# Hybrid Mamba-2/GLA block with a 32-expert layer: residual held in the output banks, tokens gathered from fp32 rows, router woven into w_out's end, biases inside the expert loop, last expert written out

## The diff under test

- The residual `x` is copied into banks 4 to 7 ahead of `w_out` (opened by four bf16 matmuls of zeros), and `w_out`, the experts' `combine` and the final norm all work in these banks.
- The mixer's six row norms are formed in one 6x256 tile, its square root and reciprocal are taken there, and six bf16 matmuls spread it to the banks.
- VectorE takes all first halves of the low parts; GpSimd no longer takes six of them.
- `xw = h * ffn_norm_w` without the row factor is transposed while `w_out` ends; the row factor goes into the logits and into `pick`. The gather reads `xw` as fp32, two matmuls for each 128 features in place of six bf16 ones. Nine bridging matmuls go away.
- `b_down` is added for each expert in bank 2 (`down_bias`), the first chunk of the next expert stands at the end of the loop body, the 32nd expert is written out behind the loop, with the last `combine` ahead of the load of `most`.
- The final norm squares in the banks and multiplies by the weight first and by the row factor last.

```diff
-            def mean_reciprocal(i):
-                bank = bk[(2, 3, 0)[i]][:, :]
-                dve.wait_ge(ms_a, i + 1)
-                v.reciprocal(bank, bank).then_inc(rec_v, 1)
+            def reciprocal_parts():
+                dve.wait_ge(ms_a, 1)
+                link(v.reciprocal(rms, rms))
+                stack_parts(rms_parts, rms, rms_rest, rms_mid, 6).then_inc(rec_v, 1)
...
+            def turn_rows(i):
+                t, half = i // 2, i % 2
+                pe.wait_ge(hw_v, i + 1)
+                for j in range(4):
+                    c = (4 * half + j) * P
+                    last = tr(bk[i][:, j * P:(j + 1) * P], xw[:, t, c:c + P], ident[:, :])
+                last.then_inc(xt_t, 1)
...
-            for i in range(BRIDGE):
-                mm(bk[0][:, 0:PACK], ident[:, :], minmask[:, :], start=True, stop=True)
...
+            turn_rows(1)
+            turn_rows(2)
             pe.wait_ge(router_in, 32)
+            logits(0, 0)
+            turn_rows(3)
+            logits(0, 1)
+            logits(1, 0)
+            logits(1, 1).then_inc(lg_t, 1)
...
-            def gather(ks):
+            def gather(ks, bank=3):
                 for k in ks:
                     for t in range(2):
-                        for i in range(3):
-                            last = mm(bk[3][:, k * SLOTS:(k + 1) * SLOTS], feature_rows(parts[:, i, t, :], k), pick[:, t, :],
-                                      start=(t == 0 and i == 0), stop=(t == 1 and i == 2))
+                        last = mm(bk[bank][:, k * SLOTS:(k + 1) * SLOTS], feature_rows(xw[:, t, :], k), pick[:, t, :],
+                                  start=(t == 0), stop=(t == 1))
                 return last
...
+            def down_bias():
+                for half in range(2):
+                    last = mm(bk[2][half * SLOTS:(half + 1) * SLOTS, :], esel[NE * half:NE * (half + 1), :],
+                              bdn[NE * half:NE * (half + 1), :], start=True, stop=False, skip_group_check=True)
+                last.then_inc(db_t, 1)
...
+            def one_expert(e, p, final):
+                pe.wait_ge(xg_rest, e + (p * NE + 1))
+                gate_up_chunk(e, p, 1)
+                pe.wait_ge(ys_a, e + (p * (NE + 1) + 1))
+                combine()
+                gate_up_chunk(e, p, 2)
...
+                pe.wait_ge(gt_a, e + (p * NE + 1))
+                down_bias()
...
+                if not final:
+                    pe.wait_ge(esel_v, e + (p * NE + 2))
+                    gate_up_bias()
+                    pe.wait_ge(xg_a, e + (p * NE + 2))
+                    gate_up_chunk(e + 1, p, 0)
+
+            def sweep(p):
+                pe.wait_ge(late_in, 4 * 16)
+                pe.wait_ge(esel_v, p * NE + 1)
+                gate_up_bias()
+                pe.wait_ge(pick_v, p * NE + 1)
+                gather(range(2), 2).then_inc(first_t, 1)
+                pe.wait_ge(table_v, 1)
+                gather(range(2, 4))
+                pe.wait_ge(xg_a, p * NE + 1)
+                gate_up_chunk(0, p, 0)
+                gather(range(4, KC)).then_inc(gath_t, 1)
+                with pe.Fori(0, NE - 1) as e:
+                    one_expert(e, p, False)
+                one_expert(NE - 1, p, True)
+                pe.wait_ge(ys_a, p * (NE + 1) + NE + 1)
+                combine((comb0_t, done_t))
+
+            sweep(0)
+            more_sweeps(pe, most_chosen(pe), sweep)
```

More of the change, by code:

```diff
@@ L717, in gla_out, with mean_squares @@
                 last.then_inc(o_t, 1)
-            def mean_squares(which):
+            def mean_squares():
                 pe.wait_ge(o_a, 8)
                 pe.wait_ge(consts, ALL_CONSTS)
-                for i in which:
-                    b, half = RSTD_AT[i]
+                for i in range(6):
                     if i < 2:
@@ L728, in mean_squares, with spread_rstd @@
                         pe.wait_ge(sqp_v, i - 1)
-                    mm(bk[b][:, half * SEQ:(half + 1) * SEQ], ones[:, :], sq[:, i, :] if i < 2 else gla_sq[:, i - 2, :],
-                       start=True, stop=True).then_inc(msq_t, 1)
+                    last = mm(bk[2][0:6, 0:SEQ], one_col[:, 5 - i:11 - i], sq[:, i, :] if i < 2 else gla_sq[:, i - 2, :],
+                              start=(i == 0), stop=(i == 5))
+                last.then_inc(msq_t, 1)
+            def spread_rstd(which):
+                pe.wait_ge(rec_v, 1)
+                for i in which:
+                    b, half = RSTD_AT[i]
+                    mm(bk[b][:, half * SEQ:(half + 1) * SEQ], rms_sel[:, i:i + 1].broadcast_to([80, P]), rms_parts,
+                       start=True, stop=True).then_inc(rstd_t, 1)
             for n in range(FIRST, NPJ):
@@ L735, in _ @@
                 t0 = 0 if n < QQ or KK <= n < ZZ else META
[L736 to L740, removed]
+                for half, low in ((0, wl_v), (1, wl_g)):
+                    pe.wait_ge(low, m + 1)
                     for k in range(4):
@@ L768, in _, with logits @@
                 if n == GG + 1:
-                    mean_squares(range(4))
-            bank_free(NPJ)
-            mean_squares((4, 5))
+                    mean_squares()
+                    for i in range(4):
+                        mm(bk[4 + i][:, :], zeros_b[:, 0:P], zeros_b[:, :], start=True, stop=False,
+                           skip_group_check=True).then_inc(zero_t, 1)
+                if n == GG + 4:
+                    spread_rstd(range(4))
+            bank_free(NPJ)
+            spread_rstd((4, 5))
+            for i in range(4):
+                pe.wait_ge(x_set, i + 1)
+            def turn_rows(i):
[5 more added lines that the diff above has]
+                last.then_inc(xt_t, 1)
+            def logits(t, part):
+                pe.wait_ge(*(((xt_v, 1), (xt_a, 1)), ((xt_v, 2), (xt_v, 3)))[t][part])
+                for k in range(4 * part, 4 * part + 4):
+                    last = mm(bk[0][:, t * NE:(t + 1) * NE], xnT[:, k, t * P:(t + 1) * P], wr[:, k, :],
+                              start=(k == 0), stop=(k == KC - 1))
+                return last
             for k in range(16):
@@ L780, in _ @@
                 for i, (half, t) in enumerate(order):
-                    pe.wait_ge(*((wl_v, first_lows(n)), (wl_g, pool_lows(n, 1)))[half])
+                    if k == 15 and i == 3:
+                        turn_rows(0)
+                    pe.wait_ge((wl_v, wl_g)[half], n - FIRST + 1)
                     cols, toks = slice(half * 512, (half + 1) * 512), slice(t * P, (t + 1) * P)
@@ L814, in _ @@
+            logits(0, 1)
+            logits(1, 0)
+            logits(1, 1).then_inc(lg_t, 1)
             for i in range(3):
-                mm(bk[3][:, 0:PACK], ident[:, :], minmask[:, :], start=True, stop=True)
+                mm(bk[1][:, 0:PACK], ident[:, :], minmask[:, :], start=True, stop=True)
             pe.wait_ge(sel_v, 1)
             pe.wait_ge(before_g, 2)
-            mm(bk[1][:, 0:NE], before[:, :], chosen[:, 0, :], start=True, stop=True)
-            mm(bk[1][:, NE:2 * NE], ones[:, :], chosen[:, 0, :], start=True, stop=False)
@@ L821, in _ @@
[L821 to L839, removed]
-                                  start=True, stop=False, skip_group_check=True)
-                last.then_inc(pg_t, 1)
@@ L843, in gather @@
-            def gather(ks):
+            mm(bk[3][:, 0:NE], before, chosen[:, 0, :], start=True, stop=True)
+            mm(bk[3][:, NE:2 * NE], ones_b[:, :], chosen[:, 0, :], start=True, stop=False)
+            mm(bk[3][:, NE:2 * NE], before, chosen[:, 1, :], start=False, stop=True)
+            mm(bk[3][:, 2 * NE:3 * NE], ones_b[:, :], chosen[:, 0, :], start=True, stop=False)
+            mm(bk[3][:, 2 * NE:3 * NE], ones_b[:, :], chosen[:, 1, :], start=False, stop=True).then_inc(rank_t, 1)
+            def gather(ks, bank=3):
@@ L850, in gather, with combine @@
                 return last
-            def combine(marks=((), ())):
+            def combine(marks=()):
                 for t in range(2):
@@ L858, in combine @@
                                   start=False, stop=False, skip_group_check=True)
-                    for mark in marks[t]:
-                        last.then_inc(mark, 1)
+                    if marks:
+                        last.then_inc(marks[t], 1)
             def gate_up(k, w, up):
@@ new lines, in gate_up_bias @@
+            def gate_up_bias():
+                for up in range(2):
+                    for half in range(2):
+                        mm(bk[up][half * SLOTS:(half + 1) * SLOTS, :], esel[NE * up:NE * (up + 1), :],
+                           bgu[NE * up:NE * (up + 1), half * 512:(half + 1) * 512],
+                           start=True, stop=False, skip_group_check=True)
+            def down_bias():
+                for half in range(2):
+                    last = mm(bk[2][half * SLOTS:(half + 1) * SLOTS, :], esel[NE * half:NE * (half + 1), :],
```

(243 more changed lines are left out.)

335 lines of the change are left out of this document (114 added, 221 removed).

## The program it belongs to

```python
u = rms_norm(h, mix_norm_w)                     # h: 272 x 1024
z, xbc, dt, q, k, v, g, a = split(u @ w_in)
y_ssd = rms_norm(ssd(xbc, dt) * silu(z))        # two groups of 512 features
y_gla = rms_norm(gla(q, k, v, a)) * silu(g)     # four heads of 256 features
h = (h + concat(y_ssd, y_gla) @ w_out)[16:]     # 256 x 1024
t = rms_norm(h, ffn_norm_w)
gates, experts = softmax(top_4(t @ w_router + b_router))
for each token and each of its 4 experts e:     # 32 experts
    gate, up = split(t @ w_gate_up[e] + b_gate_up[e])
    gate, up = min(gate, 7), clip(up, -7, 7)
    y_e = ((up + 1) * gate * sigmoid(1.702 * gate)) @ w_down[e] + b_down[e]
out = rms_norm(h + sum(gates_e * y_e), final_norm_w)
```

## The kernel as it stood

| | before |
|---|---|
| median of 3 runs | 1239.45 us (1238.87 to 1240.14) |
| the profiled execution: its own time / its span | 1240.11 us / 1238.2 us |
| TensorE busy, mean granted clock | 1123.2 us (91%), 0.988 |
| HBM read | 438.21 MB, 355 GB/s over the span |
| chain of waits, by engine | DMA 54%, PE 34%, DVE 6%, issue 3% |
| last matmul of w_out ends | about 275.5 us |
| first chunk of the first expert done | 301.8 us |
| last matmul of the last expert ends | 1221.4 us |
| TensorE idle from 212 to 230 us | 5.3 us |
| VectorE's reciprocal of one 128x512 bank, three in the program | 3.36 us |

### Its profile

One profiled execution on the slowest core, in us unless ns is written; L12 is line 12 of the kernel. 1 busy time (PEld: TensorE's weight loads), 2 busy tenths in 40 slices (PEclk: granted clock), 3 DMA queues, 4 the chain that ended last, 5 costly groups with the idle time before them and its releaser, 6 DMA issues.

```text
span 1238.2 us, 17945 instructions
## 1 busy us (share of the span) xinstructions
PE 1123.2 (91%) x7189; PEld 534.6 (43%) x7189; DVE 361.9 (29%) x842; ACT 229.2 (19%) x436; POOL 110.5 (9%) x102
## 2 busy tenths in 40 slices
PE   5879989899999999999989999999999999999995
PEld 5879869675333333333333333333333333333332
DVE  5877775764121111111111111111111111111112
ACT  4654446442010000000000000000000000000002
POOL 3533223550000000000000000000000000000000
PEclk9989999999999999999999999999999999999998
DMA  9324433446999999999999999999999999999993
GB/s 292 128 99 138 137 119 117 164 177 272 423 429 428 428 431 425 431 428 428 430 426 431 428 428 430 426 431 428 428 430 426 431 428 428 430 426 431 428 428 139
DMA packets 46320, 439.65 MB, mean 355 GB/s; under 512 B 7074, under 2 KB 7156, under 8 KB 21716
## 3 DMA queue, kind: packets, MB, share of 16 engines
q1 hardware_dynamic: 46016, 438.70, 85.4%
q0 software_dynamic: 144, 0.52, 0.1%
q10 hardware_dynamic: 132, 0.04, 0.0%
HBM read 438.21 MB, written 1.05 MB: 355 GB/s over the span
## 4 chain that ended last, share of the span: by engine, by line
DMA 54%; PE 34%; DVE 6%; issue 3%; ACT 2%; POOL 0%; SPq 0%; ACTq 0%; DVEq 0%; POOLq 0%
DMA ring<-in_w_gate_up_dram 54%; PE bank L865 14%; PE bank L592 7%; PE bank L594 4%; PE bank L929 3%; PE bank L857 1%; DVE reg_c L1239 1%; ACT wh L944 1%; DVE reg_x L1341 1%; PE bank L715 1%; PE bank L797 1%; PE bank L883 0%; PE bank L848 0%; DVE wl L1201 0%; PE bank L692 0%
## 5 line engine op out<-in xcount | busy, mean ns | idle before, releaser
L865 PE MATMUL bank<-ring,reg_s 128*64 128x512 f32 x2048 | 465.0, 598 | 52.2 <-DMA ring<-in_w_gate_up_dram 49.1
L865 PEld LDWEIGHTS bank<-ring,reg_s 128*64 128x64 f32 x2048 | 136.7, 136 | 376.1 <-issue 235.2
L1555 DVE TENSOR_SCALAR reg_a<-bank 128x512 f32<-128x512 f32 x32 | 22.1, 692 | 724.2 <-PE bank L865 724.2
L929 PE MATMUL bank<-last_slots,reg_s 128*64 128x512 f32 x1024 | 226.8, 595 | 0.0
L929 PEld LDWEIGHTS bank<-last_slots,reg_s 128*64 128x64 f32 x1024 | 70.4, 136 | 133.6 <-issue 118.2
L1132 ACT ACTIVATE reg_a<-reg_a 128x512 f32<-128x512 f32 x32 | 20.1, 629 | 559.7 <-DVE reg_a L1555 559.7
L592 PE MATMUL bank<-uh,wh 128*128 128x272 f32 (+1 forms) x352 | 107.1, 304 | 9.3 <-DVE reg_c L1239 4.7
L944 ACT ACTIVATE reg_s<-bank 128x512 f32<-128x512 f32 (+8 forms) x113 | 55.9, 495 | 319.0 <-PE bank L929 213.8
L594 PE MATMUL bank<-uh,wl 128*128 128x272 f32 (+1 forms) x352 | 102.7, 292 | 0.0
L592 PE MATMUL bank<-ul,wh 128*128 128x272 f32 (+1 forms) x352 | 102.5, 291 | 0.0
L536 POOL TENSOR_TENSOR wl<-ring,wh 128x512 fp32r<-128x512 f32 x60 | 82.5, 1377 | 134.9 <-ACT wh L944 134.9
(11 more groups left out here) (253 smaller groups left out, 751.2 us busy)
## 6 DMA issues: line engine op xcount, KB each, us to landing
ring<-in_w_gate_up_dram SPq DMA_DIRECT2D x128, 2048.0 KB, 25.5
last_slots<-in_w_down_dram SPq DMA_DIRECT2D x64, 2048.0 KB, 24.0
ring<-in_w_in_dram SPq DMA_DIRECT2D x11, 2048.0 KB, 8.0
ring<-in_w_out_dram SPq DMA_DIRECT2D x4, 2048.0 KB, 8.3
reg_x<-in_x_dram SPq DMA_DIRECT2D x2, 512.0 KB, 4.0
reg_x<-in_x_dram SPq DMA_DIRECT2D x1, 1024.0 KB, 11.2
out_dram<-reg_c SPq DMA_DIRECT2D x2, 512.0 KB, 2.6
reg_c<-in_ffn_norm_w_dram SPq DMA_DIRECT2D x1, 512.0 KB, 9.1
```

The source lines that it names most:

```text
L865: last = mm(bk[up][half * SLOTS:(half + 1) * SLOTS, :], xg[:, k, :], w[:, k % 2, up * D + half * 512:up * D + (half + 1) * 512], start=Fal ...
L929: last = mm(bk[2][half * SLOTS:(half + 1) * SLOTS, :], actT[:, j, i - 4, :], w[:, j, half * 512:(half + 1) * 512], start=(i == 4 and j == ...
L1555: v.tensor_scalar(by_hidden_tile(gateS), hidden_rows(bk[0][:, :]), LIMIT, None, ALU.min).then_inc(clip_v, 1)
```

## A guess before measuring

The experts set the end, with TensorE pacing all of them level with the weight stream. 16 - 2 - 4.5 - 5 = 4.5 us more gave 1243.5 us, 8 times in 10 between 1231 and 1255.

## Timing with the edit

Change in run time: -0.16%.

The changed kernel takes 1237.01 us (median of 20 runs, 1234.59 to 1240.85) against 1239.22 us before (20 runs, 1238.12 to 1240.21): a ratio of 0.9984, 95% interval 0.9978 to 0.9990. It is about 2 us faster; 1243.5 us had been forecast. Of the 5.1 us between the two profiled spans, about 3 therefore come from which executions were profiled.

What follows compares the result with a forecast made beforehand.

Steps and rivals of the forecast that it cites:

- the gains outside the experts: Before and after the expert loop: 2 us before w_out, 4.5 in the router and 5 at the end, 11.5 us together.
- TensorE would pace all experts: Expert loop: added TensorE work makes the period about 29.35 us from the start, level with the stream; about 16 us more.
- The gather: Each expert: from 48 bf16 to 32 fp32 records, 1.7 to about 3.65 us, 0.3 of it filling a wait.
- The bias: Each expert: `down_bias` adds 0.9 us, not half of 1.09, as only two array blocks work side by side.
- The router would give 4.5 us: Router: loses the serial norm and nine bridging matmuls, logits stay, the clock may fall; 4.5 us less.
- a fall of the clock: Router: longer narrow work may lower the clock; counted within the 4.5 us gain, with no size of its own.
- The mixer would give 2 us: Before w_out: smaller reciprocals free VectorE and give about 2 of the 5.3 us that TensorE idles.
- The end would give 5 us: After the last matmul: `combine` no longer stands behind 4.4 us of issue, final norm about level; 5 us less.
- The way to the other side: Gather overlaps loads better or bias hides: period 29.1 us, loop costs 8, router gives 7, end at 1233; no separate chance.

## Afterwards

### Why the prediction was wrong

It forecast 1243.5 us, slower than before, and the kernel became about 2 us faster. The main cause of the measured outcome is a trade. In the profiled executions the change gains 24.5 us before the experts and after them (mixer 6.9, router 11.2, end 6.4); within them it gives 19.5 us back, because TensorE's work per expert rises from 26.84 to 29.47 us, and the weights arrive every 29.37 us: TensorE now paces every expert, and the first experts no longer run ahead of the stream. Leaving out the added bias of the down product alone (1.01 us an expert) gave 1219.8 us, and the gather from bf16 alone (1.63 us an expert) gave 1218.7 us: each removes some 17 to 18 us, and neither could remove much more, since the weight stream is then the limit again. From the first reload of a slot to the last matmul these two kernels take 920.9 and 920.4 us, the kernel before 919.5. The forecast went the wrong way because the gains outside the experts were priced at 11.5 us, 6.5 of them ahead of the experts.

The profiled execution is one of the best of the changed kernel. Two kernels, one without the new bias and one with the token count loaded earlier again, run the same code up to the first reload of a slot, which in their traces comes at 289.5 and 289.4 us in place of 283.8, and of 302.0 before. So mixer and router together gain 12.5 us there and 18.1 in the profiled execution; with the 19.5 us of the experts and the 6.4 of the end as they are, the change comes out between 0.6 us slower and 5.1 us faster. This is an estimate from these traces, and the 20 executions, 1234.6 to 1240.9 us, agree with it.

- **TensorE would pace all experts, at about 29.35 us, and the loop would lose 16 us.** Right in mechanism, a little small: 29.47 us and 19.5 us. The gather was put at 3.65 us and takes 3.66 (two halves of 1.83); its net cost was put at 1.65 and the bf16 gather showed 1.63. The bias was put at 0.9 us and takes 1.0. A tenth of a microsecond an expert is 3 us in the end. (The forecast's own terms, 26.84 + 1.65 + 0.9, make 29.39 and not 29.35 us, and 4.5 us on top of 1239.45 make 1243.95; neither changes its direction.) A gather record takes 0.114 us (1.83 us for 16) with 64 moving columns, about what a logits record takes with 32 (2.61 us for 24, 0.109): in these two rows the time hardly changes with the moving columns. The Trainium skill, "TensorE: Matmul & The Clock Gate", section "LDWEIGHTS (loading the stationary operand)", has the time of a weight load grow with the columns and not with the rows, 128 / 1.2 = 107 ns; these fp32 records agree to 2 and 7%. The bf16 gather records of the kernel before, also with 128 weight columns, took 0.036 us each (0.86 us for 24), so this time holds here for the fp32 records alone. Four records of the new bias in two blocks of the array take 1.00 us, eight of the gate and up bias in four blocks 1.02 (311.36 to 312.38 us): half the work is no shorter. The same page, "Part 3: Packing small matmuls — row/col tiling", section "The mechanism", says that matmuls at different tile positions of the array overlap, which agrees with these two rows.
- **The router would give 4.5 us.** This is the step that failed most: it gave 11.2, and 8.5 in the two other traces. The logits do stay as they are, 3.7 us for 32 records, but they start before the norm is finished and end 5.0 us after `w_out` instead of 11.5, which alone is 6.5 us. The forecast set a fall of the clock against this and had no term for what stands behind the logits. There the ranks end 0.3 us after the choice of the experts instead of 2.5: before, TensorE was still in three filler matmuls when the choice was ready, and these took 4.0 us, where they now take 2.3 (the mean granted clock from 287.6 to 293.6 us was 0.72), and bf16 matmuls in place of fp32 ones form the ranks. And the first chunk starts 2.0 us after the first gather instead of 4.5: the transposes of the gates and the opening of the outputs with `b_down`, 2.0 us of the chain (295.17 to 297.17 us), are gone, as the bias is now added for each expert. So the bias that costs 1.01 us an expert had bought about 2 us here. These three parts, 6.5, 2.2 and 2.5, make up the 11.2 us; they are read from the two traces, and no run put one of them back. The clock did fall in other executions: the kernel without the bias took 17.4 us for this stretch at a mean granted clock of 0.80, and the changed kernel 14.7 us at 1.00.
- **The mixer would give 2 us, through smaller reciprocals.** It gave 6.9, and 4.5 of them come ahead of the reciprocals. The term that was missed is the move of five vector operations (the three-part split of the SSD sums) behind the transposes of the x rows, a part of the change that neither the list of changes nor the forecast names: put back, the time rises to 1241.8 us, 4.8 us more. With it put back TensorE stands idle for 4.9 of the 20 us from 80 to 100 us, before for 4.5, and in the changed kernel for 0.8. The remaining 2.4 us, in the stretch of `w_out`, were not isolated by a run. There TensorE's idle time falls from 7.6 to 5.3 us, about the forecast size; the stretch itself takes 99.6 us at a granted clock of 1.00, and 101.0 to 101.1 at 0.98 in three of the other traces, against 102.0 at 0.98 before, so at the same clock it gains about 1 us.
- **The end would give 5 us.** It gave 6.4. The load of the largest token count into TensorE's registers, which stood ahead of the last combine, was the cause as forecast (5.3 us more when put back): the last combine starts 4.4 us sooner after the last matmul. It also takes 1.99 us in place of 3.71, for which the forecast had no term. From its end to the end of the span 8.0 us became 7.7, so the final norm is about level, as forecast; this was read from the traces and not tried.
- **The way to the other side** supposed a period of 29.1 us and 7 us from the router. The time did come out on that side, but for another reason: the period was longer, not shorter, and the gains outside the loop were 1.6 to 2.1 times those forecast (18.9 us with the slower mixer and router of the two other traces, 24.5 in the profiled execution, against 11.5).

### What to carry to other kernels

When a loop has two limits close together, compare the added work of an expert with the room under the other limit over the whole loop, not with the difference of the two periods. TensorE computes 32 experts but the stream loads only 31 behind it, as the first expert's weights are loaded ahead. The changed loop takes 939.0 us at 29.47 us an expert, and 919.5 to 920.9 us when the stream is the limit; 32 experts at 0.6 us less each make up this difference. So TensorE begins to set the end at about 28.9 us an expert, and the room was about 2.0 us, not the 2.5 between 26.84 and 29.37; 2.63 were added. This is an estimate: no kernel between 28.46 and 29.47 us an expert was run. A lead that one engine has built up is worth time only while that engine stays faster; after the change the early experts no longer run ahead. And read what a moved operation stood in front of: five small vector operations, moved behind others, were worth 4.8 us, nearly as much as the 5.3 us of the count load moved behind the last combine.

### What the runs showed of the hardware

- The time of the changed kernel follows its mean granted clock: of its 20 executions, the three at 0.995 took 1234.6 to 1235.5 us and the three at 0.990 took 1240.0 to 1240.9. This is why the profiled execution, at 0.995, is below the median. The experts are not the place: from the first reload to the last matmul the granted clock is 1.00 in every trace. What differs lies ahead of them, in the stretch of `w_out` (99.5 to 99.6 us at 1.00, 101.0 to 101.1 at 0.98) and in the router (14.7 us at 1.00, 17.4 at 0.80). The kernel without the bias, which the stream limits in the experts, varies as much: 1216.5 us at 0.995, 1222.5 at 0.989.
- The same router code ran at the full clock in one execution and partly at 1.2 GHz in another. Busy times by stretch, the changed kernel and then the one without the bias (the granted clock is the third figure from the end):

```profile
268.00:284.00 16.00, 15.36 (x105) 10.21 (x102) 7.79 (x30) 6.38 (x16) 0.70 (x1) 1.00 0.98 389
```

```profile
271.00:290.00 19.00, 18.74 (x107) 12.12 (x105) 7.79 (x30) 6.37 (x16) 0.70 (x1) 0.82 0.89 360
```

- Loading one number into TensorE's registers, with the branch behind it, held the engine for 4.2 us where it was put ahead of the last combine again, and 4.4 in the kernel before; the eight matmul records behind it then took 3.81 and 3.71 us, against 1.99 without it. The granted clock was 0.50 from 1233 to 1237 us in the first of these traces.
